# Expert stage of a mixture-of-experts layer: rows gathered in four pieces and turned on VectorE

### What is the reference?

```python
def moe_ffn(h, w_router, router_bias, w_exp_gate, w_exp_up, w_exp_down, ...):
    # scores, groups, top 8 experts of each token: eidx, gate
    ...
    def expert_block(args):
        tb, gb, e = args                  # tokens of a block, their gates, the expert
        xb = h[tb]                        # rows of 1024 float32
        hid = jax.nn.silu(xb @ w_exp_gate[e]) * (xb @ w_exp_up[e])   # 256 wide
        return (hid @ w_exp_down[e]) * gb[:, None]
    ...
    routed = jnp.zeros_like(h).at[tok].add(outs.reshape(m_rows, d))
    return routed + shared
```

### What does the change do?

A gathered row is read as four pieces of 1 KB. Each row's number is spread over the four 32-row groups of partitions: VectorE masks the list with the group pattern, two small bf16 matmuls with a constant matrix replicate it, and VectorE adds the piece's number. GpSimd issues four indirect DMAs per block, each of 128 pieces. The pieces land so that VectorE's 32x32 block transpose alone gives the turned rows; it writes them into one of two buffers `xT`, and TensorE's transposes and the two copies out of PSUM go. The two matmuls of the list stand between the second and the third of gate/up's eight chunks. The lists use three PSUM banks instead of one.

```diff
 def fill_list(pe, i, c):
-            if c:
-                pe.wait_ge(s["list_ok"], b)
+            if c >= 3:
+                pe.wait_ge(s["piece_ok"], b - 2)
...
 def read_list(v, i, c):
-            v.wait_ge(s["list_ok"], b + 1)
-            v.tensor_scalar(token[:, u, :], got[:, u, 0:1], float(OUTSIDE), None, ALU.add).then_inc(s["token_ok"], 1)
+            v.tensor_tensor(spread[:, u], psum[:, list_bank[u], 0:2].unsqueeze(2).broadcast_to([P, 2, PIECES]),
+                            cst[:, C_GROUP:C_GROUP + PIECES].unsqueeze(1).broadcast_to([P, 2, PIECES]), ALU.mult).then_inc(s["spread_ok"], 1)
+
+        def spread_list(pe, u, n):
+
+            pe.wait_ge(s["spread_ok"], n)
+            for a in range(2):
+                last = pe.matmul(psum[:, list_bank[u], 16:16 + PIECES], repeat[:, :, :].rearrange("p q n -> p (q n)"),
+                                 spread[:, u, a, :], start=(a == 0), stop=(a == 1))
+            last.then_inc(s["spread_ps"], 1)
+
+        def read_pieces(v, i, c):
+
+            b, u = 6 * i + c, c % 3
+            v.wait_ge(s["spread_ps"], b + 1)
+            v.tensor_scalar(piece[:, u, :], psum[:, list_bank[u], 16:16 + PIECES], cst[:, C_PIECE:C_PIECE + 1], None,
+                            ALU.add).then_inc(s["piece_ok"], 1)
...
 def gather(pool, i, c, last_piece):
-            pool.indirect_dma_start(xg[:, u, :], None, h_rows, bass.IndirectOffsetOnAxis(ap=token[:, u, :], axis=0),
-                                    bounds_check=last_row, oob_is_err=False).then_inc(gath[c % 2], 16)
+            for g in range(PIECES):
+                pool.indirect_dma_start(xg[:, u, g * PD:(g + 1) * PD], None, h_pieces,
+                                        bass.IndirectOffsetOnAxis(ap=piece[:, u, g:g + 1], axis=0),
+                                        bounds_check=last_piece, oob_is_err=False).then_inc(gath[c % 2], 16)
...
-        def turn_rows(pe, u, chunks):
-            for k in chunks:
-                last = pe.transpose(psum[:, 1 + k // 4, (k % 4) * P:(k % 4 + 1) * P], xg[:, u, k::KC], ident)
-        ...
-        def take_rows_a(act, b): ...
-        def take_rows_v(v, b): ...
+        def turn_rows(v, i, c):
+
+            b, u = 6 * i + c, c % 3
+            v.wait_ge(gath[c % 2], 16 * PIECES * (3 * i + c // 2 + 1))
+            if c:
+                v.wait_ge(s["gu"], b - 1 + NT)
+            v.transpose(xT[c % 2].rearrange("p k (g n) -> p g k n", g=PIECES),
+                        xg[:, u, :].rearrange("p (g n k) -> p g k n", g=PIECES, k=KC)).then_inc(s["xt_ok"], 1)
...
 VectorE, block b
                                 read_list(v, i, c + 3)
+                                read_pieces(v, i, c + 3)
                                 v.wait_ge(s["list_mm"], b + 2)
                                 who(v, i, c + 4)
                                 multiply(b + 1)
-                                take_rows_v(v, b + 2)
+                                turn_rows(v, i, c + 2)
...
 TensorE, block b
-                                pe.wait_ge(s["xt_a"], b + 1)
-                                pe.wait_ge(s["xt_v"], b + 1)
-                                gate_up_lanes(pe, c)
-                                pe.wait_ge(gath[(c + 1) % 2], 16 * (3 * i + (c + 1) // 2 + 1))
-                                turn_rows(pe, (c + 1) % 3, range(KC))
+                                pe.wait_ge(s["xt_ok"], b + 1)
+                                gate_up_lanes(pe, c, (0, 1))
+                                if c:
+                                    spread_list(pe, (c + 2) % 3, b + 3)
+                                ...
+                                gate_up_lanes(pe, c, range(2, KC)).then_inc(s["gu"], 1)
```

More of the change, by code:

```diff
@@ L57 @@
 C_FOLD = C_POW + 1
-C_END = C_FOLD + NS
+C_GROUP = C_FOLD + NS
+C_PIECE = C_GROUP + 4
+C_END = C_PIECE + 1
+PIECES = 4
+PD = D // PIECES
 A_PN = 0
@@ L96, in constants @@
     c[:, C_FOLD:C_FOLD + NS] = p[:, None] % NS == np.arange(NS)[None]
+    c[:, C_GROUP:C_GROUP + 4] = p[:, None] // 32 == np.arange(4)[None]
+    c[:, C_PIECE] = p // 32 + PIECES * OUTSIDE
     c[:, C_MOD] = p % QUEUES
@@ L1190, in stage_3 @@
         got = tmp("got", [P, 3, 3])
-        token = tmp("token", [P, 3, 1], U32)
+        spread = tmp("spread", [P, 3, 2, PIECES], BF16)
+        repeat = tmp("repeat", [P, PIECES, 32], BF16)
+        piece = tmp("piece", [P, 3, PIECES], U32)
         row = tmp("row", [P, 2, 1], U32)
@@ L1206, in stage_3 @@
         cf = convg[:, :, :].rearrange("p c n -> p (c n)")
-        xT = cf[:, 0:D].rearrange("p (k n) -> p k n", k=KC)
         out = af[:, 0:2 * D].rearrange("p (s n) -> p s n", s=2)
@@ L1232, in stage_3 @@
                  "ssil shid sht "
-                 "list_mm list_ok oh_ok token_ok now_ok xt_ps xt_a xt_v gu sil_ok hid_ok ht_ps ht_ok dn out_lo out_hi pick_ok go strip_ps strip_ok").split()
+                 "list_mm list_ok spread_ok spread_ps oh_ok piece_ok now_ok xt_ok gu sil_ok hid_ok ht_ps ht_ok dn out_lo out_hi pick_ok go strip_ps strip_ok").split()
         s = {n: sem("s3_" + n) for n in names}
@@ L1249, in stage_3 @@
         gfin = room[:, 2 * D:3 * D]
+        xT = [x.rearrange("p (k n) -> p k n", k=KC) for x in (cf[:, 0:D], room[:, 3 * D + 64:4 * D + 64])]
+        list_bank = (6, 1, 2)
+        h_pieces = h_rows.rearrange("n (q d) -> (n q) d", q=PIECES)
         rows_of = expert_rows.rearrange("(n k) d -> n k d", k=TOPK)
@@ L1305, in fill_list @@
             pe.wait_ge(s["pick_ok"], LANES * b + LANES)
-            if c:
-                pe.wait_ge(s["list_ok"], b)
+            if c >= 3:
+                pe.wait_ge(s["piece_ok"], b - 2)
             for t in range(NT):
                 for j in range(LANES):
-                    last = pe.matmul(psum[j * LANE:(j + 1) * LANE, 6, 0:9], oh[:, u, t, j * LANE:(j + 1) * LANE],
+                    last = pe.matmul(psum[j * LANE:(j + 1) * LANE, list_bank[u], 0:9], oh[:, u, t, j * LANE:(j + 1) * LANE],
                                      pick[:, u, j, t, :], start=(t == 0), stop=(t == NT - 1))
@@ L1317, in read_list @@
             v.wait_ge(s["list_mm"], b + 1)
-            v.tensor_reduce(got[:, u, :], psum[:, 6, 0:9].rearrange("p (a c) -> p a c", a=3), AX.X, ALU.add).then_inc(s["list_ok"], 1)
-            v.wait_ge(s["list_ok"], b + 1)
-            v.tensor_scalar(token[:, u, :], got[:, u, 0:1], float(OUTSIDE), None, ALU.add).then_inc(s["token_ok"], 1)
-        def gather(pool, i, c, last_row):
-            b, u = 6 * i + c, c % 3
-            pool.wait_ge(s["token_ok"], b + 1)
+            v.tensor_reduce(got[:, u, :], psum[:, list_bank[u], 0:9].rearrange("p (a c) -> p a c", a=3), AX.X, ALU.add).then_inc(s["list_ok"], 1)
@@ L1325, in gather @@
+        def read_pieces(v, i, c):
+            b, u = 6 * i + c, c % 3
+            v.wait_ge(s["spread_ps"], b + 1)
+            v.tensor_scalar(piece[:, u, :], psum[:, list_bank[u], 16:16 + PIECES], cst[:, C_PIECE:C_PIECE + 1], None,
+                            ALU.add).then_inc(s["piece_ok"], 1)
+        def gather(pool, i, c, last_piece):
+            b, u = 6 * i + c, c % 3
+            pool.wait_ge(s["piece_ok"], b + 1)
             if c >= 2:
-                pool.wait_ge(gath[c % 2], 16 * (3 * i + c // 2))
+                pool.wait_ge(gath[c % 2], 16 * PIECES * (3 * i + c // 2))
@@ L1327, in gather @@
             pool.sem_inc(s["go"], 1)
-            pool.indirect_dma_start(xg[:, u, :], None, h_rows, bass.IndirectOffsetOnAxis(ap=token[:, u, :], axis=0),
-                                    bounds_check=last_row, oob_is_err=False).then_inc(gath[c % 2], 16)
-        def turn_rows(pe, u, chunks):
-            for k in chunks:
-                last = pe.transpose(psum[:, 1 + k // 4, (k % 4) * P:(k % 4 + 1) * P], xg[:, u, k::KC], ident)
-                if k % 4 == 3:
-                    last.then_inc(s["xt_ps"], 1)
@@ L1352, in gate_up, with gate_up_lanes @@
             last.then_inc(done, 1)
-        def gate_up_lanes(pe, c):
+        def gate_up_lanes(pe, c, chunks):
             gu = [gate_up_of(w) for w in wslot[c % 2]]
-            for k in range(KC):
+            for k in chunks:
                 for j in range(LANES):
                     lo = j * LANE
-                    last = pe.matmul(psum[lo:lo + LANE, 0, :].rearrange("p (a n) -> p a n", a=2), xT[:, k, lo:lo + LANE],
+                    last = pe.matmul(psum[lo:lo + LANE, 0, :].rearrange("p (a n) -> p a n", a=2), xT[c % 2][:, k, lo:lo + LANE],
                                      gu[j][:, k, :, :], start=(k == 0), stop=(k == KC - 1))
-            last.then_inc(s["gu"], 1)
+            return last
         def turn_hidden(pe, r, done):
@@ L1479, in _ @@
                 pool.memset(xg[:, :, :], 0.0).then_inc(s["zeroed"], 1)
-                last_row, last_expert_row = pool.to_reg(NTOK - 1), pool.to_reg(NTOK * TOPK - 1)
+                last_piece, last_expert_row = pool.to_reg(NTOK * PIECES - 1), pool.to_reg(NTOK * TOPK - 1)
                 pool.wait_ge(s["zeroed"], 4)
```

(41 more changed lines are left out.)

### What does the profiler show before the change?

The page is one execution under the profiler, slowest core; times in us unless marked ns, Lnnn a source line. Parts: engine busy times, 40 slices in busy tenths (PEclk is TensorE's granted clock), DMA queues, the critical chain, the costliest instruction groups (busy, mean ns, idle before and its releaser), DMA issues. The chain is left out here.

```text
span 1281.3 us, 19200 instructions
## 1 busy us (share of the span) xinstructions
PE 1173.8 (92%) x5821; PEld 494.5 (39%) x5821; DVE 434.5 (34%) x1122; ACT 216.6 (17%) x439; POOL 136.6 (11%) x155
## 2 busy tenths in 40 slices
PE   3999999998869999799999999999999999999965
PEld 1443444465423454233333333333333333333321
DVE  2213123055412548622333323333222323223256
ACT  1300100245400121111111111111111111111101
POOL 2000000000002000011111111111111111111100
PEclk9999999999779999799999999999999999899988
DMA  9975441298058100689899889897999999999495
GB/s 319 404 276 212 173 122 47 81 318 275 1 145 323 50 21 1 250 314 410 341 341 374 319 314 347 329 358 288 411 379 417 374 377 421 358 354 348 158 395 230
DMA packets 65774, 351.64 MB, mean 274 GB/s; under 512 B 11592, under 2 KB 11592, under 8 KB 32279
## 3 DMA queue, kind: packets, MB, share of 16 engines
q1 hardware_dynamic: 48766, 309.93, 63.5%
q0 software_dynamic: 15680, 37.03, 7.4%
q10 hardware_dynamic: 1240, 3.78, 0.8%
HBM read 336.03 MB, written 34.13 MB: 289 GB/s over the span
## 5 line engine op out<-in xcount | busy, mean ns | idle before, releaser
L1360 PE MATMUL psum<-sb_stream,sb_convg 128*64 128x512 f32 x1664 | 373.7, 602 | 11.6 <-DMA sb_stream<-w_exp_up 9.9
L1360 PEld LDWEIGHTS psum<-sb_stream,sb_convg 128*64 128x64 f32 x1664 | 116.8, 139 | 224.6 <-issue 223.0
L1386 PE MATMUL psum<-sb_stream,sb_hbuf 128*64 128x512 f32 x832 | 190.0, 599 | 0.0
L1496 POOL DMA_INDIRECT expert_rows<-sb_attn,sb_row x52 | 52.2, 1005 | 528.4 <-DVE sb_token L1320 275.8
L1791 DVE TENSOR_TENSOR sb_hbuf<-psum,sb_hbuf 128x256 f32<-128x256 f32 x53 | 22.5, 424 | 212.8 <-ACT sb_hbuf L1561 212.8
L1386 PEld LDWEIGHTS psum<-sb_stream,sb_hbuf 128*64 128x64 f32 x832 | 55.1, 136 | 95.4 <-issue 89.3
L1819 DVE TENSOR_SCALAR sb_attn<-psum,sb_now_gate 128x512 f32<-128x512 f32 x52 | 39.0, 751 | 149.0 <-PE psum L1386 149.0
L698 PE MATMUL psum<-sb_stream,sb_hT 128*128 128x512 f32 x192 | 86.2, 606 | 0.0
L634 PE MATMUL psum<-sb_hT,sb_stream 128*128 128x512 f32 x192 | 84.7, 596 | 1.3 <-DVE sb_hT L468 1.3
L1561 ACT ACTIVATE sb_hbuf<-psum 128x256 f32<-128x256 f32 x53 | 20.3, 383 | 372.9 <-PE psum L1360 371.6
L1334 PEld LDWEIGHTS psum<-sb_cst,sb_work 128*128 128x128 f32 x424 | 51.3, 194 | 43.0 <-issue 43.0
(11 more groups left out here) (330 smaller groups left out, 1038.1 us busy)
## 6 DMA issues: line engine op xcount, KB each, us to landing
sb_stream<-w_exp_gate SPq DMA_DIRECT2D x65, 1024.0 KB
sb_stream<-w_exp_up SPq DMA_DIRECT2D x65, 1024.0 KB
sb_stream<-w_exp_down SPq DMA_DIRECT2D x65, 1024.0 KB, 10.4
sb_stream<-w_ada SPq DMA_DIRECT2D x12, 2048.0 KB, 18.6
sb_stream<-expert_rows SPq DMA_DIRECT2D x7, 2048.0 KB, 21.0
sb_stream<-w_in SPq DMA_DIRECT2D x6, 2048.0 KB, 14.8
sb_stream<-cache_k SPq DMA_DIRECT2D x8, 1024.0 KB, 11.9
sb_stream<-cache_v SPq DMA_DIRECT2D x8, 1024.0 KB, 15.1
```

The costliest lines, as they stand in the source:

```text
L1360: last = pe.matmul(psum[lo:lo + LANE, 0, :].rearrange("p (a n) -> p a n", a=2), xT[:, k, lo:lo + LANE], gu[j][:, k, :, :], start=(k == 0), ...
L1386: last = pe.matmul(psum[lo:lo + LANE, 4 + n, :], hidT[:, k, lo:lo + LANE], dn[j][:, k, n * 512:(n + 1) * 512], start=(k == 0), stop=(k == 1))
L1496: pool.indirect_dma_start(expert_rows, bass.IndirectOffsetOnAxis(ap=row[:, u, :], axis=0), out[:, u, :], None, bounds_check=last_expert_ro ...
```

### How long did it take before?

| what | value |
|---|---|
| time, median of three runs | 1285.86 us |
| span of the profiled execution | 1281.3 us |
| TensorE matmul busy | 1173.8 us (92%) |
| VectorE busy | 434.5 us (34%) |
| ScalarE busy | 216.6 us (17%) |
| GpSimd busy | 136.6 us (11%) |
| DMA over the span | 351.64 MB, mean 274 GB/s |
| 1120 to 1200 us: TensorE busy, DMA share | 80.00 us, 0.87 |
| gate/up of the experts (L1360) | 1664 matmuls, 373.7 us busy |
| down of the experts (L1386) | 832 matmuls, 190.0 us busy |
| transposes of gathered rows (L1334) | 424 matmuls, 61.4 us busy |
| copy of turned rows, VectorE (L1344) | 54, 37.3 us busy |

### Faster or slower?

The edit saved 1.2% of the run time.

The changed kernel takes 1268.41 us (median of five runs, 1264.41 to 1272.85); the kernel before, run beside it, 1283.87 us (five runs, 1283.02 to 1287.05). The ratio is 0.9877, with a 95% interval of 0.9847 to 0.9908: 15.5 us, or 1.2%, faster. The span of the profiled execution went from 1281.3 to 1266.6 us.

What follows compares the result with a forecast made beforehand. TensorE was taken to set the pace in steady expert blocks, with DMA limiting the middle 200 us. From 1286 us, 34 us saved over 36 blocks and 5 us added for gather packets gave 1257 us, range 1238 to 1282.

Steps and rivals of the forecast that it cites:

- 34 us of gain: Expert stage, 560 to 920 us and the last 80 us: 36 blocks each give their full 0.94 us of TensorE time.
- 5 us for the packets of the gather: Expert stage, 920 to 1120 us: four times the packets in a gather cost DMA time, estimated at 5 us.
- The saving per block: Steady expert block on TensorE: 1.09 us of transposes go, 0.15 us of small bf16 products come, 0.94 us saved.
- Nothing new on the path: Expert block: VectorE's turn replaces a copy and falls beside the 3.6 us down product; two buffers let it run ahead.
- The step that failed: Expert stage: of 52 blocks, 36 outside 920 to 1120 us give 0.94 us each, 34 us; DMA share about 0.96.
- the middle: Expert stage from 920 to 1120 us, where DMA is at 0.97 and TensorE already waits: these 200 us give nothing.
- The blocks that already waited: Expert stage, 920 to 1120 us, DMA at 0.97: no gain, and an estimated 5 us lost to gather packets.
- The rival: Expert-stage gather: four issues and 2 us longer landings make each block wait 1 us, about 1309 us; slower by over 0.3%: 0.18.

### Why the prediction had the direction right and the gain nearly double

The main cause of the measured outcome: taking the eight transposes of a block off TensorE shortens an undisturbed block from 12.28 to 11.33 us, 48.5 us over 51 intervals; the weights then arrive too late more often, and TensorE's waits for them grow from 9.9 us in 4 waits to 37.9 us in 17. The stage keeps 13.7 us of the 48.5, the kernel 15.5 us: 1283.87 to 1268.41 us. The forecast was 1257 us, in a range of 1238 to 1282: 34 us of gain, less 5 us for the packets of the gather.

- The saving per block. The prediction took 1.09 us of transposes away, added 0.15 us for the two small products that spread the list, a guess below the 0.27 us of two float32 transposes, and got 0.94 us. Measured: 0.95 us, with the list products at 0.14 us. Adding eight transposes back to the changed kernel, and nothing else, brought 1290.7 us and blocks of 12.50 us.
- Nothing new on the path. VectorE's turn beside the down product was forecast to be hidden. It takes 2.04 us and TensorE waits for it once in 52 blocks, 1.7 us. One reading was off without effect: silu and multiply, said to run beside the down product, ran beside the transposes in the kernel before (multiply ends at 617.39 us, down starts at 617.53); in the changed kernel they do run beside it.
- The step that failed: how many blocks can give the 0.94 us. The prediction read a mean DMA share of 0.89 over 360 us, found that the saving would lift it to 0.96, and so gave 36 blocks their full saving, 34 us. Measured, the share rose to 0.93 only and the blocks on either side of the middle kept 18.1 us: 1.4 before block 2, 15.0 of 26.6 from block 2 to 30, 1.7 of 6.7 in the last seven. The weights come in bursts, which a mean share hides: in the kernel before, 5 us stretches with shares of 0.19 and 1.04 lie inside the 360 us. In the changed kernel the DMA engines are full (406 to 423 GB/s over 15 us around one wait) when both lanes of successive blocks need new experts, and have room (0.74 in a 5 us stretch) soon after, because the next loads are issued only when gate/up, itself late, has freed their slot. How much of the waits is the rate of the loads and how much their late issue, no run separates.
- The blocks that already waited. They were to give nothing and lose 5 us to the packets, a figure that no row gave. Blocks 30 to 44 lost 4.4 us, so the size fits by luck: with rows gathered whole, the same blocks took 192.0 us (193.1 with pieces, 188.8 before) and TensorE waited 37.9 us as well. TensorE now reaches block 30 17.8 us earlier (898.6 instead of 916.4 us), and block 44 only 13.5 us earlier; its waits for weights there grew from 9.9 to 25.9 us. What sets the arrival of the weights there was not isolated.
- That the weights take the gain back is shown by a pair of runs in which half of the gate and up weights were not loaded: 1265.6 us with the old turn and 1216.6 us with the new one. There the whole saving stands, 49.0 us, with the four pieces and their issues in place and no wait for weights left.
- The remainder. 48.5 - 28.0 of added waits - 13.7 kept leaves 6.8 us, of which 0.5 us is the first interval, shorter than the others, which gave 0.41 us and not 0.95. Most of the rest is slower products: TensorE's gate/up products were busy for 389.3 us in the changed kernel and for 378.6 with half of the weights, against 373.7 and 367.3 with the old turn, so their excess grew by 4.3 us, from 6.4 to 10.7. After a wait of 5.26 us the granted clock was 0.50, the 1.2 GHz level, and eight products took 3.68 us instead of 1.91.
- The rival. The prediction's strongest way to slower was that four gathers per block, with longer landings, become the wait, at about 1309 us. VectorE waited for a gather once, 8.2 us ahead of the first block, and never in the loop.

The Trainium skill, "TensorE: Matmul & The Clock Gate", section "What's actually happening", knows just two levels of that clock, 1.2 and 2.4 GHz; this trace agrees, with 5 us stretches of 0.50 and of 1.00, and 0.96 and 0.86 only in the stretches where it changes.

### What carries over to other kernels?

Where one engine is always busy and the DMA engines show 0.89, time taken off that engine is paid only as far as the loads can come earlier too: look at the blocks that need most bytes, not at the mean, and count what each must receive between the moment its buffer comes free and its use. A cheap way to price this on the chip is to run both versions with part of the loads left out: the difference between them (here 49 us, against 15.5 with all loads) is the engine's share, and what is missing belongs to the loads. The next thing to try on such a kernel is the order of the loads, more slots or fewer bytes, before less work on TensorE; of these only fewer bytes were tried here, in the pair with half of the weights.

### What did the runs show of the hardware?

- The DMA engines carried 406 to 423 GB/s of mostly HBM reads at full share while TensorE waited. The Trainium skill, "DMA: Bandwidth & Descriptors", section "Where 436 GB/s comes from", gives about 358 GB/s as the limit that binds between HBM and SBUF and 435 GB/s as the fabric's. This trace, of a kernel on one core, lies above the first and under the second.
- Splitting every gather from one DMA of 128 rows of 4 KB into four of 128 pieces of 1 KB moved the share of the DMA queue that GpSimd issues into from 7.4% of a span of 1281.3 us to 7.8% of 1266.6 us: 98.8 instead of 94.8 us of the 16 engines' time, 4 us more for 4 times as many issues. With the rows gathered whole in the changed kernel it was 7.6% of 1263.9 us, 96.1 us. The shares are rounded to 0.1%, which is 1.3 us.
- VectorE's 32x32 block transpose of 128x1024 float32, read in steps of eight elements, took 2.04 us; the copies of 128x512 out of PSUM that it replaced took 0.69 us on VectorE and 0.58 us on ScalarE.
